# Placing a count's total one projection unit earlier, behind the step's transposes, in a hybrid decoder trunk

**Profile.** How to read it: one execution, slowest core, us unless ns; L and a number is a source line. 1 busy time by engine, 2 the same in 40 slices (tenths; PEclk the granted TensorE clock), 3 DMA queues, 4 the chain that set the end, 5 groups by cost and what they waited for, 6 DMA issues and landing times. The chain is left out here.

```text
span 7098.6 us, 62940 instructions
## 1 busy us (share of the span) xinstructions
PE 5819.0 (82%) x22670; PEld 3628.6 (51%) x22746; DVE 3100.6 (44%) x6958; ACT 1281.1 (18%) x2460; POOL 738.1 (10%) x776
## 2 busy tenths in 40 slices
PE   6999577456598899999989986764655998999997
PEld 4544465335466556654455435553344674566543
DVE  3256543468844234430032655433688442334300
ACT  2310122131134111100032002220311431111000
POOL 2400355000000000000033003540000000000000
PEclk9999677575578999999999995875755889999999
DMA  4231323120000231112132322321200002311122
GB/s 146 85 102 66 86 78 87 28 68 7 14 13 13 101 120 58 55 55 67 51 117 73 116 75 65 92 74 26 64 14 7 20 6 107 120 57 59 57 70 89
DMA packets 358056, 462.85 MB, mean 65 GB/s; under 512 B 70258, under 2 KB 261172, under 8 KB 357332
## 3 DMA queue, kind: packets, MB, share of 16 engines
q1 hardware_dynamic: 320932, 358.82, 15.8%
q0 software_dynamic: 36864, 100.71, 4.7%
HBM read 347.87 MB, written 121.69 MB: 66 GB/s over the span
## 5 line engine op out<-in xcount | busy, mean ns | idle before, releaser
L396 PE MATMUL pp<-w_in,nT 128*128 128x512 f32 x2016 | 907.9, 596 | 0.0
L3240 PE MATMUL pm<-w_down,hT 128*128 128x512 f32 x1584 | 686.0, 596 | 24.6 <-DMA hT<-scratch_hT 24.6
L3167 PE MATMUL pg<-nT,wgu 128*128 128x364 f32 (+1 forms) x2112 | 671.4, 471 | 15.9 <-DMA wgu<-in_w_up 15.9
L3167 PE MATMUL pu<-nT,wgu 128*128 128x364 f32 (+1 forms) x2112 | 665.1, 468 | 0.0
L396 PEld LDWEIGHTS pp<-w_in,nT 128*128 128x128 f32 x2016 | 374.8, 191 | 427.4 <-issue 426.7
L3167 PEld LDWEIGHTS pg<-nT,wgu 128*128 128x128 f32 x2112 | 404.1, 191 | 261.3 <-issue 21.8
L3167 PEld LDWEIGHTS pu<-nT,wgu 128*128 128x128 f32 x2112 | 401.3, 190 | 242.3
L3240 PEld LDWEIGHTS pm<-w_down,hT 128*128 128x128 f32 x1584 | 302.9, 191 | 407.1 <-issue 407.1
L2211 DVE TENSOR_SCALAR_CACHE_REDUCE area<-score,cand 128x384 f32<-128x384 f32 x372 | 351.0, 943 | 10.8 <-PE bank L1767 1.3
L2422 POOL DMA_INDIRECT k_sel<-in_cache_k,kv_idx x256 | 245.2, 958 | 1015.6 <-DVE kv_idx L2566 863.3
L3192 DVE TENSOR_SCALAR sig<-exp_neg 128x364 f32<-128x364 f32 x132 | 46.1, 349 | 681.3 <-ACT exp_neg L3178 681.3
(11 more groups left out here) (655 smaller groups left out, 8698.6 us busy)
## 6 DMA issues: line engine op xcount, KB each, us to landing
w_in<-in_w_in SPq DMA_DIRECT2D x14, 2048.0 KB, 9.7
scratch_hT<-hT SPq DMA_DIRECT2D x44, 576.0 KB, 2.8
hT<-scratch_hT SPq DMA_DIRECT2D x18, 1408.0 KB, 7.4
wgu<-in_w_gate SPq DMA_DIRECT2D x44, 512.0 KB, 4.0
wgu<-in_w_up SPq DMA_DIRECT2D x44, 512.0 KB, 5.2
w_down<-in_w_down SPq DMA_DIRECT2D x22, 1024.0 KB
x_all<-scratch_x SPq DMA_DIRECT2D x27, 512.0 KB, 7.7
a_tile<-scratch_pa SPq DMA_DIRECT2D x18, 516.0 KB
```

The lines of the kernel that those rows point to most:

```text
L396: ins = pe.matmul(pp[u % 2][:, 0:cw], nT[:, k, t * P:(t + 1) * P], w[:, k, 0:cw], start=(k == 0), stop=(k == KT - 1))
L3167: ins = pe.matmul(bank[:, 0:cw], wb[b][:, which, k, :], nT[:, k, c0:c0 + cw], start=(k == 0), stop=(k == KT - 1))
L3240: ins = pe.matmul(pm[b][n][:, :], h[b][:, k, :], w[:, k, n * 512:(n + 1) * 512], start=(k == 0), stop=(k == FT - 1))
```

**Starting point.**

- time, median of 3 runs: 7115.63 us (7098.9 to 7116.8)
- profiled execution: 7100.61 us, span 7098.6 us
- TensorE busy: 5819.0 us, 82%
- VectorE busy: 3100.6 us, 44%
- ScalarE busy: 1281.1 us, 18%
- L396 projection matmuls (front stage): 907.9 us, x2016, mean 596 ns
- L658 counts with a candidate: 281.9 us, x62, mean 4546 ns
- mean granted TensorE clock: 0.843

**Reference program.**

```python
def index_scores(iq, iw, ik, mask):
    s = jnp.einsum('bthd,bsd->bths', iq.astype(jnp.float32), ik.astype(jnp.float32))
    s = jax.nn.relu(s * IDX_DIM ** -0.5)
    score = jnp.einsum('bths,bth->bts', s, iw.astype(jnp.float32) * IDX_HEADS ** -0.5)
    return jnp.where(mask[None], score, -jnp.inf)
...
    proj = h @ p['w_in'][l]          # (1024 + 64 rows, 1024) @ (1024, 3600)
...
    sc = index_scores(iq, iw, ik_all, key_pos[None, :] <= q_pos[:, None])
    vals, idx = lax.top_k(sc, n_sel)   # n_sel = 256
```

**Modification.** In TensorE's step, the transposes of unit u-2 move ahead of the total, and the total of count k is issued in step COUNT0 + k instead of COUNT0 + k + 1 (COUNT0 is 29). The last two totals of that series (k = BITS + 2) move a step earlier with it. The streams of VectorE, ScalarE and the DMA queues stay as they are.

```diff
--- before.py
+++ after.py
@@ -472,7 +472,9 @@
                     unit(u)
                     if u == ENDED:
                         weigh(NJ - 1)
-                    k = u - COUNT0 - 1
+                    if 2 <= u < NTURN + 2:
+                        turn_out(u - 2)
+                    k = u - COUNT0
                     if 0 <= k <= BITS:
                         pe.wait_ge(counted, k + 1)
                         pe.matmul(ptot[:, k:k + 1], pair, cnt[:, k:k + 1], start=True, stop=True).then_inc(total, 1)
@@ -480,8 +482,6 @@
                         pe.wait_ge(fin_c, 1)
                         pe.matmul(pfin[:, 0:2], pair, fin[:, :], start=True, stop=True)
                         pe.matmul(pfin[:, 2:3], below, fin[:, 1:2], start=True, stop=True).then_inc(fin_p, 1)
-                    if 2 <= u < NTURN + 2:
-                        turn_out(u - 2)
```

**Effect.** Slower: a run takes 2.3% more time than it did.

| | before | after |
|---|---|---|
| time, median of 10 runs each | 7100.15 us (7076.81 to 7138.54) | 7269.39 us (7243.85 to 7287.66) |
| profiled execution, span | 7098.6 us | 7276.5 us |
| nine steps 29 to 37, from the first transposes to the end of the unit behind the last | 65.17 us (layer 2: 65.18) | 137.81 us (layer 2: 137.56) |
| mean granted clock in these steps, layer 1 | 1.00 | 0.78 |

The ratio is 1.0229 with a 95% interval of 1.0207 to 1.0252. A second measurement of the same kernel gave 1.0209 (1.0178 to 1.0239). The kernel is slower: 163 us by the first ratio and 149 by the second, while the medians lie 169 and 157 us apart.

The account below looks back on a forecast made before the run. The prediction took TensorE to bound the front stage while the counts run. It added 103.5 us of waits and 30 us of lower clock to 7115.6 us, giving 7249 us, with a range of 7212 to 7290.

Parts of the forecast that it names:

- What bounds this stage of the kernel before: Front stage, during the 32 threshold counts: TensorE bounds it at 7.26 us a step, VectorE's 4.55 us count fits beside.
- Which steps lose: Front stage, both layers: in steps 29 to 37 unit and count no longer overlap; from step 38 on nothing is lost.
- The wait: TensorE between units, steps 29 to 37: 6.14 us instead of 0.39, 5.75 us more each, 103.5 us over both layers.
- The clock: Falls to 1.2 GHz in a good part of 18 waits; 2.25 us per slow unit, 40 if all, 30 taken.
- The table's earlier end: Table work ends about 7 us earlier in each layer; VectorE idled 27.34 us there for TensorE, so nothing comes back.
- The outcome named as the likeliest on the other side: Front stage: counts still overlap units, earlier table ends the stage 7 us earlier per layer, 7101 us; chance of faster 0.02.
- The sum: Whole kernel: 7115.6 + 103.5 + 30 = 7249 us, range 7212 to 7290; 7219 if the clock holds; chance of slower 0.95.

**Why the prediction was right, and what it undersized.**

**The cause.** The front stage runs in steps, each with one projection unit on TensorE. In the nine steps that still have transposes while the counts run (29 to 37), VectorE's stream holds the copy of the transposes ahead of the count. The changed TensorE stream issues the transposes after its unit, and right behind them the count's total, the small matmul that adds the two halves of a count. The count, 4.55 us, then can't start before the unit is done, and the next unit can't start before the count is done. The profile shows 18 waits (nine in each of two layers) of 5.4 to 5.6 us, 99.6 us in all, where there were none, and 145 us more in these steps with what follows from the waits. With VectorE's count placed ahead of its copy, and TensorE's stream left as changed, the kernel took 7104.8 us (ratio 1.0015, 0.9996 to 1.0034): no loss is left that the interval shows. The Trainium skill, "TensorE: Matmul & The Clock Gate", section "Architectural detail: the array is 16× 32×32, not 1× 128×128", says that VectorE works strictly in the order of its queue. The trace agrees: the count stood ready to run, with its total long there, while VectorE idled 8.68 us for a copy ahead of it.

**What bounds this stage of the kernel before** was named as TensorE, with the count hidden beside each unit. Right: a step took 7.26 us, and a count of 4.55 us begun at 431.43 was done 1.2 us ahead of the next total at 437.18.

**Which steps lose** was forecast as 29 to 37 and no others. Right: all later steps kept 7.09 us. In a kernel that moves the totals only from step 37 on, so that only one step of the nine waits, the nine steps rose by 8.2 us in the first layer and 9.4 in the second, and the time by 21 us (ratio 1.0029, 1.0009 to 1.0048). With the transposes moved alone, and the totals in their old step, the kernel took 7108.9 us (ratio 1.0011, 0.999 to 1.0033).

**The wait** was sized at 5.75 us for each step, 103.5 us in all. From one unit to the next the nine gaps sum to 57.3 us in each layer against 3.3 before, so it is 54 us a layer, 108 in all. The term was 4 us short, and the clock explains that: the total too ran at the low clock (0.59 us for 0.28), and with TensorE kept busy in the waits the nine gaps summed to 55.4 us, 104 us more than before over both layers.

**The clock** was expected to fall in "a good part" of the waits, with 2.25 us lost for each unit, 40 us if in all; 30 us was taken. This term was undersized. The clock fell in all 18, and the units took 8.5 to 9.8 us for 7.03: 18.7 us in the first layer and 18.5 in the second, 37 us, or 2.1 for each. When matmuls that nobody reads kept TensorE busy during the same waits, the clock stayed at 1.00, the units were back at 7.11 us, the nine steps took 118.0 us instead of 137.8, and the time was 7220.5 us. So of the 145 us, about 40 are the clock's and about 105 the bare waits'. The Trainium skill, "TensorE: Matmul & The Clock Gate", section "HAM oscillation — how this bites in real kernels", describes a kernel in which a wait for a DMA before every group of matmuls makes every group begin at the low clock. The trace agrees for waits on a count: 18 units of 18 began at 1.2 GHz.

**The table's earlier end** was to give nothing back. Right: TensorE's last unit still ends the stage, and VectorE's last wait for it only grew, from 27.3 to 34.2 us. The kernel with VectorE's count ahead of its copy, whose table is earlier as well, was not faster than the kernel before. The outcome named as the likeliest on the other side, 7101 us with counts that still overlap and a stage that ends 7 us earlier, came in neither part.

**The sum** was 7249 us in a range of 7212 to 7290. Measured were 7269 us, and 7266 in the second measurement. Part of this closeness is luck: the forecast loss was 133 us, the nine steps alone lost 145, and the base of the forecast, 7115.6 us from three runs, was 15 us above the later median of ten, which hid the 12 us that the clock and wait terms were short.

Of the 149 to 169 us lost, the nine steps explain 145, which is 1.0204 as a ratio. The second interval (1.0178 to 1.0239) holds that, and the first (1.0207 to 1.0252) begins just above it. The remainder is not shown to belong to the change. In the profile that showed most of it, it lay in the stage behind the table (from the first matmul on the page counts to the first on the RWKV states), which took 1218 us over both layers against 1189 before. But that stage took 1200 us in another profile of the same kernel, 1217 us in the kernel with a single waiting step, 1204 us in the one with TensorE kept busy, and 1186 and 1206 us in the two kernels with no wait. Its length goes with its clock: the shortest passage, 586 us, had a mean granted clock of 0.70, the longest, 613 us, one of 0.66. Whether a few microseconds of it follow from the change stays open.

**What to carry to other kernels.**

When two engines hand work back and forth each step, read both streams together: an instruction moved earlier on one engine is only early if what it waits for does not stand, in the other engine's in-order stream, behind something this engine issues just before it. Here a total one unit earlier closed such a ring for nine steps and cost 145 us; turning two calls round on the other engine opened it again. Price such a wait as what it adds from one group of dense matmuls to the next, plus the slow start of the group behind it: here 6.0 us and another 2.1.

**What the runs showed of the hardware.**

The granted clock did not fall at a fixed distance from TensorE's last matmul. In the first wait of the first layer it was at 0.50 through all of 417 to 418 us, and its mean over 412.10 to 417.00 was 0.77, which puts the fall at about 414.7, some 2.2 us after the end of the transposes. In the second wait, of nearly the same length, the mean over 431 to 432 us was 0.91, which puts it at about 431.8, some 4.5 us after them. The next unit took 8.66 us behind the early fall and 9.84 behind the late one, and the units went on alternating between some 8.6 and some 9.7 us, in both layers and in both profiles of the kernel.

One wait breaks the pattern, the first of the second layer in the first profile. There the clock was still at 1.00 until 4036.00, 5.1 us after the transposes, and at 0.64 from 4036 to 4037; the unit behind it took 8.53 us, the shortest of the 18. So neither the length of the wait nor a late fall alone says how slow the next unit is: behind waits of 5.4 to 5.6 us in the runs above it took from 8.5 to 10.1 us.
